# Expert weights of a mixture-of-experts layer: gate and up loaded as float32 and cast on chip, down cast ahead in longer runs, TensorE reading every fourth weight column

### Which function is being tuned?

```python
# D_MODEL 1024, N_EXPERTS 16, D_EXPERT 2048, cap = 2 * 4096 // 16 = 512 tokens per expert and sample
def expert_choice_ffn(h, w_router, w_gate, w_up, w_down):
    logits = jnp.einsum('bnd,de->bne', h, w_router, preferred_element_type=jnp.float32)
    aff = jax.nn.softmax(logits, axis=-1)
    top_w, top_idx = lax.top_k(jnp.swapaxes(aff, 1, 2), cap)
    xe = jax.vmap(lambda hb, ib: hb[ib])(h, top_idx)
    g = jnp.einsum('becd,edf->becf', xe, w_gate)
    u = jnp.einsum('becd,edf->becf', xe, w_up)
    y = jnp.einsum('becf,efd->becd', jax.nn.silu(g) * u, w_down)
    y = y * top_w[..., None].astype(y.dtype)
    return <y scattered back and added, token by token>

def reference(...):
    # adaLN + RMSNorm, one input projection, chunked gMLP mixer, windowed attention mixer,
    # sigmoid-gated merge, output projection, residual:  x = x + g1 * (merged @ w_out)
    h2 = modulate(rmsnorm(x, norm2_g), sh2, sc2)
    x = x + g2 * expert_choice_ffn(h2, w_router, w_exp_gate, w_exp_up, w_exp_down)
    return rmsnorm(x, final_g)
```

### What does the change do?

Gate and up are no longer cast ahead. In stage 4 they are loaded as float32 in pieces of 1 MB (two of eight row blocks by 1024 columns) into five staging buffers, and VectorE casts each piece to bfloat16, 16 pieces per expert, between its other steps; the pieces of expert 0 are cast by ScalarE during stage 3. Down is still cast ahead, in 32 DMAs in place of 160, with a layout in which a partition holds four consecutive rows (16 KB of float32 in one run, 8 KB of bfloat16); so hidden column 4i+j of a block must lie in partition i, and the gate and up matmuls take every fourth column of their weights as the stationary operand. Down has one buffer in place of two. Banks 6 and 7 are kept for the transposes, which move in between the down matmuls of the expert before; ScalarE does all their evacuations, and VectorE does both scalings of the output in one instruction. Two broadcast tiles are released after stage 2 to make room.

```diff
-    wg_s = nc.dram_tensor("wg_s", [NE, 4, 128, 8, 512], BF16, kind="Internal").ap()
-    wu_s = nc.dram_tensor("wu_s", [NE, 4, 128, 8, 512], BF16, kind="Internal").ap()
-    wd_s = nc.dram_tensor("wd_s", [NE, 128, 16, D], BF16, kind="Internal").ap()
+    wd_s = nc.dram_tensor("wd_s", [NE, 128, 4, 4 * D], BF16, kind="Internal").ap()
...
-    wdv = wed_d.rearrange("e (c p) f -> e p c f", p=128)
+    wdv = wed_d.rearrange("e (u p j) f -> e p u (j f)", p=128, j=4)
...
     def pool_cast_to(upto):
-        while cast_n[0] < min(upto, 160):
-            ex, j = divmod(cast_n[0], 10)
-            if j < 8:
-                u = j // 2
-                src, dst = (wgv, wg_s) if j % 2 == 0 else (wuv, wu_s)
-                i = pool.dma_start(out=dst[ex, u], in_=src[ex, :, :, u * 512:(u + 1) * 512])
-            else:
-                c = slice((j - 8) * 8, (j - 7) * 8)
-                i = pool.dma_start(out=wd_s[ex][:, c, :], in_=wdv[ex, :, c, :])
-            i.then_inc(s_cast, 16)
+        while cast_n[0] < min(upto, 2 * NE):
+            ex, j = divmod(cast_n[0], 2)
+            c = slice(j * 2, (j + 1) * 2)
+            pool.dma_start(out=wd_s[ex][:, c, :], in_=wdv[ex, :, c, :]).then_inc(s_cast, 16)
             cast_n[0] += 1
...
+        mid = ExitStack()
+        A2_bc = sb(mid, "A2_bc", [128, D])
+        B2_bc = sb(mid, "B2_bc", [128, D])
...
@@ -566,7 +559,7 @@
                 join([pool], end0)
                 pool.wait_ge(s_bias, 8)
                 for i in range(NT + 2):
-                    pool_cast_to(int(160 * (i + 1) / 66.0))
+                    pool_cast_to(int(2 * NE * (i + 1) / 66.0))
                     t = i - 1
                     if 0 <= t < NT:
                         for h in range(2):
...
+
+        mid.close()
+        e4 = ExitStack()
+        NS = 5
+        wgu = [[sb(e4, "w%s%d" % ("gu"[m], h), [128, 8, 1024], BF16) for h in range(2)] for m in range(2)]
+        wd = sb(e4, "wd", [128, 4, 4 * D], BF16)
+        stg = [sb(e4, "stg%d" % i, [128, 2, 1024]) for i in range(NS)]
+        s_stg = [sem("stg%d_loaded" % i) for i in range(NS)]
+        s_cst_a, s_cst_d = sem("piece_cast_act"), sem("piece_cast_dve")
+        s_wd = sem("wd_loaded")
+        s_gu, s_dn = sem("gate_up_pe"), sem("down_pe")
+
+        def piece(P):
+
+            ex, r = divmod(P, 16)
+            h, kq, m = r // 8, (r % 8) // 2, r % 2
+            return ex, h, kq, m
+
+        def cast_at(P):
+
+            return (s_cst_a, P + 1) if P < 16 else (s_cst_d, P - 15)
+
+        def sp_piece(P):
+            ex, h, kq, m = piece(P)
+            if P >= NS:
+                sp.wait_ge(*cast_at(P - NS))
+            src = (wgv, wuv)[m][ex, :, 2 * kq:2 * kq + 2, h * 1024:(h + 1) * 1024]
+            sp.dma_start(out=stg[P % NS][:], in_=src).then_inc(s_stg[P % NS], 16)
+
+        def sp_wd(ex, hh):
+            if hh == 0 and ex >= 1:
+                sp.wait_ge(s_dn, 8 * ex)
+                sp.wait_ge(s_wd, 32 * ex)
+            c = slice(hh * 2, (hh + 1) * 2)
+            sp.dma_start(out=wd[:, c, :], in_=wd_s[ex][:, c, :]).then_inc(s_wd, 16)
+
+        def stage4_sp():
+            join([sp], end2)
+            sp.wait_ge(s_cast, 16 * 2 * NE)
+            for P in range(16 * NE):
+                sp_piece(P)
+                if P >= 16 and P % 16 in (1, 2):
+                    sp_wd(P // 16 - 1, P % 16 - 1)
+            sp_wd(NE - 1, 0)
+            sp_wd(NE - 1, 1)
+
+        def act_first_casts():
+            join([act], end2)
+            for P in range(16):
+                ex, h, kq, m = piece(P)
+                act.wait_ge(s_stg[P % NS], 16 * (P // NS + 1))
+                act.activation(out=wgu[m][h][:, 2 * kq:2 * kq + 2, :], in_=stg[P % NS][:],
+                               func=AF.Copy).then_inc(s_cst_a, 1)
...
-            def sp_unit(gu):
-                ex, u = gu // 4, gu % 4
-                if gu >= 4:
-                    sp.wait_ge(s_gu, 8 * (gu - 3))
-                sp.dma_start(out=wgu[gu % 4][:, 0, :, :], in_=wg_s[ex, u]).then_inc(s_wgu[gu % 4], 16)
-                sp.dma_start(out=wgu[gu % 4][:, 1, :, :], in_=wu_s[ex, u]).then_inc(s_wgu[gu % 4], 16)
-
-            def sp_wd(ex):
-                if ex >= 2:
-                    sp.wait_ge(s_dn, 8 * (ex - 1))
-                for hh in range(2):
-                    c = slice(hh * 8, (hh + 1) * 8)
-                    sp.dma_start(out=wd[ex % 2][:, c, :], in_=wd_s[ex][:, c, :]).then_inc(s_wd[ex % 2], 16)
-
-            def stage4_sp():
-                join([sp], end3)
-                sp.wait_ge(s_cast, 16 * 160)
-                sp_unit(0)
-                sp_unit(1)
-                sp_wd(0)
-                sp_unit(2)
-                for ex in range(NE):
-                    for u in range(4):
-                        if 4 * ex + u + 3 < 4 * NE:
-                            sp_unit(4 * ex + u + 3)
-                        if u == 3 and ex + 1 < NE:
-                            sp_wd(ex + 1)
...
+            def bank(ex, i):
+
+                return (40 * ex + i) % 6
+
+            def pe_bank(ex, i):
+                if 40 * ex + i >= 6:
+                    e, v = divmod(40 * ex + i - 6, 40)
+                    if v >= 32:
+                        pe.wait_ge(s_ysc, 8 * e + v - 31)
+                    elif v % 2:
+                        pe.wait_ge(s_prod, 16 * e + v // 2 + 1)
+                    else:
+                        pe.wait_ge(s_silu2, 16 * e + v // 2 + 1)
+                return ps[bank(ex, i)]
+
             def pe_xeT(ex, k):
-                if ex >= 1:
-                    pe.wait_ge(s_ysc, 8 * (ex - 1) + k + 1)
                 if k == 0:
                     pe.wait_ge(s_xe[ex % 2], 64 * (ex // 2 + 1))
+                if 8 * ex + k >= 2:
+                    pe.wait_ge(s_xt_act, 8 * ex + k - 1)
                 for c in range(4):
-                    i = pe.transpose(bank_b(k)[:, c * 128:(c + 1) * 128], xe[ex % 2][c][:, k * 128:(k + 1) * 128], ident_b[:])
+                    i = pe.transpose(bank_b(6 + k % 2)[:, c * 128:(c + 1) * 128], xe[ex % 2][c][:, k * 128:(k + 1) * 128],
+                                     ident_b[:])
                 i.then_inc(s_xt_pe, 1)
-            def pe_gate(ex, fc):
-                w = wgu[(4 * ex + fc // 4) % 4]
-                f = (fc % 4) * 128
-                if fc % 4 == 0:
-                    pe.wait_ge(s_wgu[fc // 4], 32 * (ex + 1))
+            def pe_gate_up(ex, fc):
+                h, f0 = fc // 8, (fc // 4 % 2) * 512 + fc % 4
                 if fc == 0:
-                    pe.wait_ge(s_xt_act, 4 * ex + 4)
-                    pe.wait_ge(s_xt_dve, 4 * ex + 4)
-                if fc >= 4:
-                    pe.wait_ge(s_silu2, 16 * ex + fc - 3)
-                pe_acc(ps[2 * fc % 8][:], [(w[:, 0, k, f:f + 128], xeT[:, k, :]) for k in range(8)]).then_inc(s_gu, 1)
-                if fc >= 4:
-                    pe.wait_ge(s_prod, 16 * ex + fc - 3)
-                pe_acc(ps[(2 * fc + 1) % 8][:], [(w[:, 1, k, f:f + 128], xeT[:, k, :]) for k in range(8)]).then_inc(s_gu, 1)
-
-            def pe_down(ex, c, h):
-                j = 2 * c + h
+                    pe.wait_ge(s_xt_act, 8 * ex + 8)
+                if fc % 8 == 0:
+                    pe.wait_ge(*cast_at(16 * ex + 8 * h + 7))
+                for m in range(2):
+                    o = pe_bank(ex, 2 * fc + m)
+                    pe_acc(o[:], [(wgu[m][h][:, k, f0:f0 + 509:4], xeT[:, k, :]) for k in range(8)]).then_inc(s_gu, 1)
+
+            def pe_down(ex, j):
+                c, h = divmod(j, 2)
                 if j == 0:
-                    pe.wait_ge(s_wd[ex % 2], 32 * (ex // 2 + 1))
+                    pe.wait_ge(s_wd, 32 * (ex + 1))
                     pe.wait_ge(s_prod, 16 * ex + 16)
-                    pe.wait_ge(s_silu2, 16 * ex + 16)
-                pe_acc(ps[j][:], [(hTm[:, fc, c * 128:(c + 1) * 128], wd[ex % 2][:, fc, half(h)]) for fc in range(16)]
+                o = pe_bank(ex, 32 + j)
+                pe_acc(o[:], [(hTm[:, fc, c * 128:(c + 1) * 128], wd[:, fc // 4, (fc % 4) * D + h * 512:(fc % 4) * D + h * 512 + 512]) for fc in range(16)]
                        ).then_inc(s_dn, 1)
             def stage4_pe():
                 join([pe], end3)
+                for k in range(8):
+                    pe_xeT(0, k)
                 for ex in range(NE):
-                    for k in range(8):
-                        pe_xeT(ex, k)
                     for fc in range(16):
-                        pe_gate(ex, fc)
-                    for c in range(4):
-                        for h in range(2):
-                            pe_down(ex, c, h)
-
-            def act_y(ex, c, h):
-                act.wait_ge(s_dn, 8 * ex + 2 * c + h + 1)
-                if c == 0 and h == 0:
-                    act.wait_ge(s_ag[ex % 3], 64 * (ex // 3 + 1))
-                if ex >= 1 and h == 0:
-                    act.wait_ge(s_ysb[c], 16 * ex)
```

(92 more changed lines are left out.)

### What does the profiler show before the change?

One profiled execution on the slowest core, in us unless ns is written; L12 is line 12 of the kernel. 1 busy time (PEld: TensorE's weight loads), 2 busy tenths in 40 slices (PEclk: granted clock), 3 DMA queues, 4 the chain that ended last, 5 costly groups with the idle time before them and its releaser, 6 DMA issues.

```text
span 4691.4 us, 57072 instructions; the slowest of 8 cores (4650.1 to 4691.4 us)
## 1 busy us (share of the span) xinstructions
PE 3295.5 (70%) x17785; PEld 1624.6 (35%) x17785; DVE 1630.3 (35%) x4805; ACT 1391.3 (30%) x2843; POOL 706.8 (15%) x758
## 2 busy tenths in 40 slices
PE   4675464845137767667766777629999999999990
PEld 4232232322013333333333333324444444444440
DVE  0253242532124444454455455351212212222225
ACT  0142242422024444444444444301112112112113
POOL 1011021111111111111111121002112112111000
PEclk9887777877558788888888888759999999999995
DMA  8699999999967475347445454317565565565528
GB/s 187 187 133 127 128 136 126 143 127 121 165 107 110 100 116 103 88 96 136 98 91 129 94 104 91 90 41 238 184 195 166 185 190 171 188 182 171 186 61 296
DMA packets 276965, 655.06 MB, mean 140 GB/s; under 512 B 19872, under 2 KB 152768, under 8 KB 256064
## 3 DMA queue, kind: packets, MB, share of 16 engines
q0 software_dynamic: 189984, 268.46, 42.9%
q1 hardware_dynamic: 85776, 382.67, 23.2%
q10 hardware_dynamic: 912, 0.28, 0.0%
HBM read 775.87 MB, written 294.39 MB: 228 GB/s over the span
## 4 chain that ended last, share of the span: by engine, by line
PE 55%; issue 14%; DVE 14%; DMA 9%; ACT 4%; POOL 2%; another core or an unknown queue 1%; DVEq 1%; SPq 0%; ACTq 0%; POOLq 0%
PE ps L126 49%; DMA s_xt<-x 3%; PE ps L788 2%; DMA s_wblk<-w_ada 2%; ACT s_hT L348 2%; DVE s_qrot L1131 1%; DVE s_rt L1126 1%; DMA s_xin<-acc_s 1%; DMA s_xt<-w_out 1%; DVE s_h2f L1193 1%; PE ps L803 1%; DVE s_rt L1132 1%; DVE s_h2f L1196 1%; DVE s_qrot L1135 1%
## 5 line engine op out<-in xcount | busy, mean ns | idle before, releaser
L126 PE MATMUL ps<-s_w,s_hT 128*128 128x512 bf16 x2832 | 776.8, 429 | 266.9 <-ACT s_hT L348 146.5
L126 PE MATMUL ps<-s_xeT,s_wgu 128*128 128x512 bf16 x4096 | 888.5, 380 | 20.5 <-DVE s_xeT L1711 19.1
L126 PEld LDWEIGHTS ps<-s_xeT,s_wgu 128*128 128x128 bf16 x4096 | 400.0, 98 | 503.9 <-issue 25.4
L126 PEld LDWEIGHTS ps<-s_w,s_hT 128*128 128x128 bf16 x2832 | 294.4, 108 | 662.4 <-issue 433.9
L126 PE MATMUL ps<-s_wd,s_hTm 128*128 128x512 bf16 x2048 | 444.6, 379 | 18.3 <-DVE s_hTm L1715 18.3
L1004 ACT ACTIVATE s_PT<-ps 128x512 bf16<-128x512 f32 x632 | 348.9, 599 | 280.0 <-PE ps L788 280.0
L1715 DVE TENSOR_TENSOR s_hTm<-ps,s_sg 128x512 bf16<-128x512 f32 x256 | 176.5, 692 | 729.1 <-PE ps L126 690.4
L1701 ACT ACTIVATE s_sg<-ps 128x512 f32<-128x512 f32 x256 | 152.2, 597 | 721.1 <-PE ps L126 709.1
L126 PEld LDWEIGHTS ps<-s_wd,s_hTm 128*128 128x128 bf16 x2048 | 199.2, 98 | 263.7 <-issue 25.7
L1623 POOL DMA_INDIRECT acc_s<-s_ysb,s_idx_i x64 | 100.9, 1576 | 1163.7 <-DVE s_ysb L1720 1083.5
L788 PE MATMUL ps<-s_QT,s_KTc 64*128 64x512 bf16 x256 | 107.7, 446 | 174.0 <-DVE s_yb L1164 174.0
(11 more groups left out here) (214 smaller groups left out, 4294.5 us busy)
## 6 DMA issues: line engine op xcount, KB each, us to landing
wg_s<-w_exp_gate POOLq DMA_DIRECT2D x64, 1024.0 KB, 24.1
wu_s<-w_exp_up POOLq DMA_DIRECT2D x64, 1024.0 KB, 24.6
wd_s<-w_exp_down POOLq DMA_DIRECT2D x32, 2048.0 KB, 37.9
s_wgu<-wg_s SPq DMA_DIRECT2D x64, 1024.0 KB, 7.1
s_wgu<-wu_s SPq DMA_DIRECT2D x64, 1024.0 KB, 9.3
s_wd<-wd_s SPq DMA_DIRECT2D x32, 2048.0 KB, 14.5
s_xt<-x SPq DMA_DIRECT2D x64, 512.0 KB, 9.4
s_wblk<-w_ada SPq DMA_DIRECT2D x12, 2048.0 KB, 10.4
```

The costliest lines, as they stand in the source:

```text
L126: inst = pe.matmul(out, l, r, start=(i == 0), stop=(i == n - 1))
```

### What were the times without the change?

| stretch of the profiled execution, us | PE busy | DVE busy | granted clock | DMA share | GB/s |
|---|---|---|---|---|---|
| 300 to 700 (stage 1) | 236.39 | 150.12 | 0.77 | 1.02 | 131 |
| 700 to 1100 (stage 1) | 240.91 | 156.92 | 0.78 | 1.01 | 133 |
| 1100 to 1300 (stage 1 to 2) | 41.53 | 31.80 | 0.60 | 1.02 | 146 |
| 1300 to 1800 (stage 2) | 322.13 | 221.48 | 0.77 | 0.63 | 106 |
| 2300 to 2800 (stage 2) | 353.45 | 244.93 | 0.85 | 0.52 | 111 |
| 3400 to 3700 (stage 4) | 291.35 | 60.55 | 1.00 | 0.61 | 186 |
| 4000 to 4300 (stage 4) | 291.73 | 61.07 | 1.00 | 0.60 | 189 |

### What did the forecast say?

Cast traffic was taken to bind stages 1 and 2, and TensorE stage 4. The sum 4717 - 220 - 70 - 100 - 30 + 25 = 4322 was put at 4300 us, range 4190 to 4440 us.

### What happened to the run time?

The edit saved 3.9% of the run time.

The changed kernel took 4521.76, 4531.23 and 4535.07 us, the kernel before 4711.98 and 4716.8 us. The ratio is 0.961, 95% interval 0.9584 to 0.9635: faster by 3.9%.

The account below looks back on a forecast made before the run.

Parts of the forecast that it names:

- Stage 1: Stage 1: GpSimd's stalls at issuing casts vanish, leaving 32 tiles of 22.9 us and some 30 us of drain; minus 220 us.
- The gap before stage 2: Before stage 2: its own weights no longer wait in the queue behind leftover casts; minus 70 us.
- Stage 2: Stage 2: each tile's 7 to 8 us wait for its token load shortens by some 3 us; minus 100 us.
- Transposes moved into the down phase: Stage 4, where TensorE binds: moving the transposes gives about 2 us per expert; minus 30 us.
- DMA room in stage 4: Stage 4: 20 MB per expert in place of 12 brings the DMA share to some 85%; 15 us allowed for waits.
- VectorE's casts: Stage 4: 16 casts of 2048 elements add about 24 us beside 17 us of other work in 87, so they fit.
- Strided weight loads: Stage 4: the strided weight load should stay hidden, at 98 ns against some 220 per matmul.
- ScalarE's casts in stage 3: Stage 3: ScalarE's casts delay the stage; 10 us allowed.
- the last 22 us to 4300: Whole kernel: lowered from 4322 to 4300 us since less traffic may help stage 2 more than counted.

### Why was the prediction right in direction and wrong in size?

The main cause of the gain is that the gate and up casts are gone from stages 1 and 2. They stopped GpSimd for 409 us in total at the issue of a cast, 62 to 86 us at a time and 349 us in all in stage 1 (the 32 tiles of the first mixer), with the tile pipeline behind it. Stage 1 fell from 981 to 724 us and the gap before stage 2 (attention, merge and router) from 133 to 76 us. Leaving those casts out of the kernel before, and letting every expert read the weights of the first, made it 4361 to 4369 us from 4709 to 4711, and brought stage 2 to its start at 1005 us, where the change has 1010 and the kernel before 1327.

Two steps made the forecast of 4300 us miss by some 230 us. Stage 4 (the experts) was forecast to gain 30 us and lose 15, and it lost 101 (1397 to 1498 us), because float32 pieces read in unbroken stretches (runs) of 4 KB fill the DMA engines. Reading the same bytes in runs of 8 KB, each piece one unbroken megabyte, brought stage 4 to 1379 us and the kernel to 4407 to 4425 us. Stage 2 was forecast to gain 100 us and lost 36 (1721 to 1757 us), because the casts of down that stay now read runs of 16 KB and lengthen the token load that starts beside them. With 4 KB runs it took 1708 us, with no cast at all 1656.

Point by point:

- **Stage 1, forecast -220 us, measured -257.** The stalls vanished, and a tile kept its 22.3 to 23.3 us. The forecast took the new stage as 32 tiles of 22.9 us and 30 us of drain, 763 us; it took 724, which is 22.6 per tile with the drain in it. That 349 us of stalls gave back only 257 is no contradiction: TensorE went on with work that was ready at the start of each stall, 27.85 us in the first 62 us and 26.88 in the 85 us of the longest.
- **The gap before stage 2, forecast -70 us, measured -57.** Right in kind and 13 us too large; the 76 us that stay are on the chain of waits mostly loads of stage 2's own weights.
- **Stage 2, forecast -100 us, measured +36.** This step failed twice. It took a token load of 7 to 8 us on the chain of waits for 3 us of gain in every tile; with no cast at all in stage 2 the load lands in 3.5 us and the stage takes 1656 us, only 65 less than before, as the chain goes on through the other engines' work at 49 to 51 us per tile. And it counted the bytes of the casts that stay but not the length of their runs. The forecast was even lowered from 4322 to 4300 us, as less traffic might help stage 2 more; that went the wrong way too. Each cast of down in 16 KB runs is issued together with a token load and stretches it to 11 us, its tile to 56 us, against 50.6 us for the tiles between. With these casts read in 4 KB runs, the load took 7.3 us, the tile about 52 us and the stage 1708 us in place of 1757. That run length sets the load's time is shown; why is not. The Trainium skill, page "DMA: Bandwidth & Descriptors", section "Queues, rings and completion order", states that a DMA engine takes turns between its queues by whole packets. By that rule a load beside longer packets would wait longer, and the traces agree in direction, by packets as the profile counts them: 7.7 KB per packet of the cast queue with the 11 us loads, 1.9 KB with the 7.3 us loads.
- **Transposes moved into the down phase, forecast -30 us.** Right in mechanism, and hidden under the loads. With 8 KB runs it shows: an expert took 85.9 us in place of 87.4, about 1.5 us where 2 were counted, and the stage 1379 us beside 1397.
- **DMA room in stage 4, forecast a DMA share of 85% and 15 us of waits, measured 97% and 119 us of waits (1498 us against the 1379 with 8 KB runs).** This is the term that was mis-sized. It took the rate of the kernel before, 147 MB in 38.4% of 1000 us (384 GB/s of busy time), for packets of 8.8 KB on average, and applied it to loads of 4.6 KB per packet, which got 273 GB/s. An expert's 21 MB (16.8 of gate and up, 4.2 of down) at 273 GB/s are 77 us, and with the 16% that gathers and scatters take beside them that makes 92 us, where an expert had 87; it took 94. (The 273 GB/s come from the same stretch, so this only shows that the account adds up.) The chain of waits runs through 30 us loads of single megabyte pieces. With 4 MB fewer per expert in the same 4 KB runs the rate was 268 GB/s and the stage took 1408 us. Length of the runs and pattern in memory (4 KB runs skip every other 4 KB) were changed together; which of the two sets the rate is open, and so is why 8 KB runs got 338 and not 384.
- **VectorE's casts, forecast to fit.** Right. A cast of 2048 elements takes 1.23 us, less than the 1.5 us taken from a row of another operation, and with half the casting left out stage 4 still took 1502 us. The waits of TensorE for VectorE's products in the profile (54.6 us between 3100 and 4100 us) are VectorE waiting for pieces, handed on: with 8 KB runs they were 12.3.
- **Strided weight loads, forecast hidden.** Right. A weight load of every fourth column took 114 ns where it was 98 (113 at a clock of 1.00, with 8 KB runs, beside 98 for the contiguous loads of the same kernel), and it stays hidden: the first expert's 256 matmuls in a row took 57.65 us against 57.27, and at full clock eight of them 1.73 us in both kernels. The Trainium skill, page "SBUF — State Buffer", section "Door 1: The DMA port swizzle (why `[64,N]` ≈ `[32,N]`)", puts the step up to which bfloat16 can be read without loss at 8 elements; the step here is 4. The matmul pace agrees, though the weight load itself did become 16 ns longer.
- **ScalarE's casts in stage 3, forecast +10 us, measured +9** for stage 3 and the first gather together.

By terms: the forecast sum was -395 us (4717 to 4322; the last 22 us to 4300 had no term); stage 2 missed by 136 us and stage 4 by 116, stage 1 gave 37 more than forecast, the gap before stage 2 gave 13 less and stage 3 cost 1 less, which comes to the 168 us that were measured.

### What carries over to other kernels?

Forecast a stage's DMA load from rows with the same run length as the new transfers, not from the bytes and the old rate: here 4 KB runs with gaps got 273 GB/s of busy time and unbroken megabytes in 8 KB runs 338, and that decided whether TensorE waited. When a queue of casts or other bulk transfers runs beside small loads that stand on the chain of waits, look at what is issued at the same moment and how long its runs are. And before counting a shorter load as a gain, measure the stage without the traffic: the chain had only 65 of the expected 100 us to give.

### What did the runs show of the hardware that was not expected?

- SyncE's queue in stage 4, bytes by busy time of the 16 engines: 273 GB/s with 4.6 KB per packet (mostly pieces that read every other 4 KB), 338 GB/s with 8.1 KB per packet (one unbroken megabyte per transfer), with all eight cores loading.
- A 512 KB token load took 3.5 us to landing (median) with no cast beside it, 7.3 us on the chain beside a cast from 4 KB runs, and 11 us beside one from 16 KB runs, at the same bytes per cast.
- A weight load with every fourth bfloat16 column took 113 to 114 ns and a contiguous one 98; the matmuls behind it kept their pace (eight in 1.73 us).
- VectorE casts float32 to bfloat16 at 0.69 us per 1024 elements a partition and 1.23 us per 2048.
